# Three pairs of score banks, one bank for group sums and one for fill matmuls

## The edit

The scores go to three pairs of banks and are issued three rounds ahead in place of two. The group sums keep one bank (the seventh) for all groups, and all fills use the eighth. The exponentials and the copies follow their banks; nothing else in the program changes.

```diff
--- before.py
+++ after.py
@@ -1006,27 +1006,27 @@
     K_END = [r for r, n in FILL_END.items() if n == 2 * LATE_S - 1][0]
 
     def s_bank(r, b):
-        return PP[r % 2][:, b, :]
+        return PP[r % 3][:, b, :]
 
     def o_bank(k):
-        return PS[4 + k % 2]
+        return PS[6]
 
     def p2_pe():
         pe.wait_ge(*at("kconst", 0))
-        for r in range(min(2, NR)):
+        for r in range(min(3, NR)):
             scores(r)
         for r in range(NR):
             h, g, units = ROUNDS[r]
             pe.wait_ge(*at("exp", r))
-            if r + 2 < NR:
-                scores(r + 2)
+            if r + 3 < NR:
+                scores(r + 3)
             values(r)
             for n, i in SLOTS_AT.get(r, []):
                 fill(n, i)
 
     def fill(n, i):
 
-        x, b = FILL[n], 6 + n % 2
+        x, b = FILL[n], 7
         if i == 0:
             if x[0] == "k":
                 pe.wait_ge(*at("bxj", x[1]))
@@ -1054,7 +1054,7 @@
         K, Q = KALL[h % 2], QH[h % 2]
         new = r == 0 or ROUNDS[r - 1][0] != h
         for b in range(2):
-            claim((r % 2) * 2 + b, "exp", r, wait=r < 2)
+            claim((r % 3) * 2 + b, "exp", r, wait=r < 3)
         if new:
             pe.wait_ge(*at("k", h, 0))
             pe.wait_ge(*at("q", h))
@@ -1105,7 +1105,7 @@
         if head:
             if g == 0:
                 pe.wait_ge(*at("v", h, 0))
-            claim(4 + k % 2, "o_free", k)
+            claim(6, "o_free", k)
         if g == 1 and head:
             pe.wait_ge(*at("v", h, 1))
         if h == 0 and r == K0_LAST:
@@ -1148,7 +1148,7 @@
                     *tick("act_e", "exp48", h))
                 act.activation(out=PT[r % 4][:, 0, :], in_=s_bank(r, 0), func=AF.Exp).then_inc(*tick("act_e", "exp", r))
             else:
-                act.activation(out=PT[r % 4][:, :, 0:390], in_=PP[r % 2][:, :, 0:390], func=AF.Exp).then_inc(
+                act.activation(out=PT[r % 4][:, :, 0:390], in_=PP[r % 3][:, :, 0:390], func=AF.Exp).then_inc(
                     *tick("act_e", "exp", r))
 
     def p2_dve():
@@ -1167,7 +1167,7 @@
         normalise(47)
 
     def fill_copy(n):
-        x, ps = FILL[n], PS[6 + n % 2]
+        x, ps = FILL[n], PS[7]
         dve.wait_ge(*at("fill_ps", n))
         if x[0] == "k":
             if n >= 2:
```

## The program it belongs to

```python
def _fox_block(q, fq, qpos, k, v, fk, kpos):
    s = jnp.einsum('bqhd,bkhd->bhqk', q, k, preferred_element_type=jnp.float32) * (FOX_HEAD_DIM ** -0.5)
    s = s + jnp.transpose(fq, (0, 2, 1))[:, :, :, None] - jnp.transpose(fk, (0, 2, 1))[:, :, None, :]
    s = jnp.where(kpos[None, :] <= qpos[:, None], s, -jnp.inf)
    p = jax.nn.softmax(s, axis=-1)
    return jnp.einsum('bhqk,bkhd->bqhd', p.astype(v.dtype), v)
...
    k_all = jnp.concatenate([k_hist, k], axis=1)
    v_all = jnp.concatenate([v_hist, v], axis=1)
    F = jnp.cumsum(jnp.concatenate([lf_hist.astype(jnp.float32), logf], axis=1), axis=1)
    ob = _fox_attention(q, F[:, past:], k_all, v_all, F, past).reshape(B, T, FOX_WIDTH)
...
        mk = (mem_prompt @ w_mk[l]).reshape(B, N_MEM, MEM_HEADS, MEM_HEAD_DIM)
        mv = (mem_prompt @ w_mv[l]).reshape(B, N_MEM, MEM_HEADS, MEM_HEAD_DIM)
```

## Baseline

| | before |
|---|---|
| median of 3 runs | 3199.69 us (3197.46 to 3208.91) |
| the profiled execution | 3194.96 us |
| span of its slowest core (core 2) | 3193.9 us |
| TensorE matmuls busy | 3105.4 us (97%) |
| VectorE busy | 1428.4 us (45%) |
| ScalarE busy | 1142.1 us (36%) |
| granted TensorE clock, mean, core 2 | 0.991 |
| spans of the eight cores | 3159.7 to 3193.9 us |

### Its profile

The page is one execution under the profiler, slowest core; times in us unless marked ns, Lnnn a source line. Parts: engine busy times, 40 slices in busy tenths (PEclk is TensorE's granted clock), DMA queues, the critical chain, the costliest instruction groups (busy, mean ns, idle before and its releaser), DMA issues.

```text
span 3193.9 us, 53986 instructions; the slowest of 8 cores (3159.7 to 3193.9 us)
## 1 busy us (share of the span) xinstructions
PE 3105.4 (97%) x20137; PEld 1885.1 (59%) x20303; DVE 1428.4 (45%) x2037; ACT 1142.1 (36%) x1958; POOL 147.8 (5%) x265
## 2 busy tenths in 40 slices
PE   6999999999999999999999999999999999999998
PEld 5874655556555566666666546645666666664443
DVE  0694988503001122323223472477665656651117
ACT  0011111112211488888889522212333333330000
POOL 1101000000000001101110000000000000000000
PEclk9999999999999999999999999999999999999999
DMA  9757875665748467677897548655444334436546
GB/s 128 121 93 169 130 154 104 152 139 126 172 97 132 124 154 164 163 177 159 164 185 155 165 147 151 120 146 146 92 80 80 67 66 80 80 61 159 131 130 220
DMA packets 178863, 421.77 MB, mean 132 GB/s; under 512 B 34100, under 2 KB 113252, under 8 KB 163562
## 3 DMA queue, kind: packets, MB, share of 16 engines
q0 software_dynamic: 47648, 214.95, 37.9%
q1 hardware_dynamic: 130960, 203.35, 23.7%
HBM read 486.53 MB, written 117.29 MB: 189 GB/s over the span
## 4 chain that ended last, share of the span: by engine, by line
PE 93%; DMA 4%; issue 1%; DVE 1%; ACT 0%; another core or an unknown queue 0%; POOL 0%; SPq 0%; DVEq 0%; ACTq 0%; POOLq 0%
PE pp L201 55%; PE pp L1965 9%; PE pp L1090 8%; PE pp L1126 8%; PE pp L1463 6%; PE pp L1040 3%; DMA sb_XJ<-xk 2%; PE pp L1044 1%; DMA sb_xT<-xq 1%; PE pp L1047 1%; DMA den<-sb_OS 0%; DMA sb_WR<-wgq 0%; PE pp L1494 0%; DMA sb_VH<-vr 0%; PE pp L1961 0%
## 5 line engine op out<-in xcount | busy, mean ns | idle before, releaser
L201 PE MATMUL pp<-sb_XT,sb_WS 128*128 128x357 bf16 (+1 forms) x4992 | 761.4, 315 | 1.2 <-DVE sb_XT L1504 1.2
L1151 ACT ACTIVATE sb_PT<-pp 128x780 bf16<-128x780 f32 x768 | 624.0, 821 | 75.9 <-PE pp L1090 34.0
L201 PEld LDWEIGHTS pp<-sb_XT,sb_WS 128*128 128x128 bf16 x4992 | 485.1, 97 | 274.0 <-issue 1.3
L201 PE MATMUL pp<-sb_WV,sb_XJ 128*128 128x384 bf16 (+2 forms) x3072 | 457.3, 312 | 2.9 <-DMA sb_XJ<-xk 2.9
L1090 PE MATMUL pp<-sb_QH,sb_KALL 78*128 78x390 bf16 (+2 forms) x1920 | 388.6, 295 | 7.2 <-ACT sb_KST L512 1.1
L201 PEld LDWEIGHTS pp<-sb_WV,sb_XJ 128*128 128x128 bf16 x3072 | 301.6, 98 | 156.1 <-issue 7.1
L1126 PE MATMUL pp<-sb_PT,sb_VH 128*65 128x390 bf16 (+2 forms) x1920 | 382.2, 296 | 2.7 <-DMA sb_VH<-vr 2.1
L201 PE MATMUL pp<-sb_XJ,sb_WK 128*128 128x512 bf16 x1566 | 346.6, 380 | 8.9 <-DMA sb_XJ<-xk 7.0
L611 DVE SCALAR_TENSOR_TENSOR sb_ACC<-sb_CIN,sb_wc,sb_ACC 128x1040 f32<-128x1040 f32 x232 | 301.2, 1298 | 0.0
L201 PEld LDWEIGHTS pp<-sb_XJ,sb_WK 128*128 128x128 bf16 x1600 | 157.0, 98 | 193.8 <-issue 9.9
L1909 ACT ACTIVATE sb_CB<-sb_HB,sb_bff,sb_wff 128x1072 f32<-128x1072 f32 x88 | 112.7, 1281 | 400.0 <-DVE sb_HB L1933 400.0
(11 more groups left out here) (260 smaller groups left out, 2394.3 us busy)
## 6 DMA issues: line engine op xcount, KB each, us to landing
sb_WS<-w_up POOLq DMA_DIRECT2D x22, 2048.0 KB, 14.5
sb_XJ<-xk POOLq DMA_DIRECT2D x16, 2048.0 KB, 21.4
xkb<-sb_XJ SPq DMA_DIRECT2D x14, 2048.0 KB, 27.5
sb_BXJ<-xkb POOLq DMA_DIRECT2D x56, 512.0 KB, 6.4
vr<-sb_VST SPq DMA_DIRECT2D x16, 1040.0 KB, 23.1
sb_VH<-vr SPq DMA_DIRECT2D x60, 260.0 KB, 5.1
sb_KALL<-ktr SPq DMA_DIRECT2D x60, 257.5 KB
ktr<-sb_KST SPq DMA_DIRECT2D x50, 256.0 KB, 13.3
```

Source lines behind the costliest of these rows:

```text
L201: inst = pe.matmul(out, lhsT=l, rhs=r, start=(i == 0), stop=(i == n - 1))
L1151: act.activation(out=PT[r % 4][:, :, 0:390], in_=PP[r % 2][:, :, 0:390], func=AF.Exp).then_inc(*tick("act_e", "exp", r))
```

## On the chip

Run time went up by 1.2%.

The changed kernel takes 3242.47 us in the median of 6 runs (3226.01 to 3805.21), the kernel before beside it 3200.3 us (3197.46 to 3474.33). The ratio is 1.0116, with a 95% interval from 1.0094 to 1.0139: slower by about 37 us. (The highest values of both are of executions in which the cores of one die ran at a lower clock; the ratio leaves such runs out.) The profiled execution of the changed kernel took 3243.79 us, and its slowest core is core 4.

The account below looks back on a forecast made before the run. The prediction took TensorE to bound the attention stage, with ScalarE close behind. Stalls of 39 us, less 13 us absorbed and 8 us given back, made +18 us: 3218 us, range 3200 to 3236 us.

Parts of the forecast that it names:

- the 21 us taken off for the third score pair: Attention stage: 8 us given back from ScalarE's waits for scores, and 13 us of stalls absorbed in later rounds.
- the 3 us for copies behind VectorE's normalising: Attention stage: copies that free the single banks sometimes queue behind VectorE's normalising, costing 3 us.
- That TensorE is the limit of the stage: Attention stage: TensorE is busy 710.29 of 720 us, and later stages follow it, so its loss reaches the end in full.
- Stalls at fills of the key projection: 28 fills sharing one bank: 14 stalls of 0.42 us and 14 of 0.75 us where a copy goes first, 16 us.
- Stalls at group ends: At 48 group ends a 525 ns copy now stands between two groups: 0.33 us each, 16 us.
- Small stalls of the late part: Later rounds: 4 us at the 24 memory fills, plus the later group ends at 0.33 us each.
- What the third pair gives back, 8 us: ScalarE's 34.0 us wait for scores: 4 us back in the first 448 rounds, about 4 us in the 336 later.
- what it lets ScalarE run through, 13 us: Later rounds: three score pairs let ScalarE run through stalls, so 13 us of the 39 us are absorbed.
- 49 ns of unexplained idle time per exponential: Before ScalarE's exponentials: 37.9 us of idle time without a releaser, taken as the cost of one exponential after another.
- TensorE has slack in the later rounds: Later rounds: TensorE has slack against ScalarE, put at about 0.87 us a round, so 13 us of stalls are absorbed.

## Review

### Why the prediction was wrong

The main cause of the slowdown is TensorE standing still at PSUM banks that have no second. The stage grew from 716.1 to 757.8 us (+41.7 us, mean of eight cores), and with the two single banks alone, the scores left on two pairs, it took 756.0 us and the kernel was 1.0135 times as long as before (1.0118 to 1.0153). The way was forecast and the size was not: +18 us in place of some 37 us by the ratio, 3218 us in place of 3242.47 us, outside the range of 3200 to 3236 us. The step that failed is the 21 us taken off for the third score pair, of which at most 6.2 us were there; the 3 us for copies behind VectorE's normalising were too few as well in the changed kernel. Step by step:

- That TensorE is the limit of the stage, so that a stall there reaches the end: right. TensorE's waits for VectorE's copies went from 0.7 us to over 30 us on one core, while the exponential stayed at 821 ns.
- Stalls at fills of the key projection, 16 us: right. With only the fills put on one bank the early part of the stage, where each round has such a matmul, grew by 16.1 us on seven of eight cores. One stall is 0.51 us where only the cast stands in the way and mostly 0.77 us where a copy goes first, against 0.42 and 0.75 us foreseen.
- Stalls at group ends, 0.33 us each: right. With only the sums on one bank the early part grew by 10.0 us, over 28 group ends 0.36 us each.
- Small stalls of the late part, 4 us at the fills of the memory projections and some 7 us at the remaining group ends: right in sum. With both single banks, two score pairs, and the normalising left out, the late part took 310.3 us against 299.9 us for the kernel before without it, +10.4 us.
- Copies that queue behind VectorE's normalising, 3 us: too small in the changed kernel. Leaving out the normalising took 13.0 us from its late part (318.0 to 305.0 us) and 1.6 us from that of the kernel before, so there the term is 11.4 us. With both single banks but two score pairs the same change took only 4.9 us (315.2 to 310.3 us), which leaves 3.3 us, the size foreseen. So the term is 3 to 11 us, and why it differs is open. The prediction named the normalising (3.8 us of work in the case shown) and not the wait in front of it. VectorE waits up to 16 us for a denominator's trip through memory (a store, then a load), and in its one queue the copy that frees the bank stands behind that wait; one such case stopped TensorE for 5.11 us. The kernel before had the same wait, 16.13 us, hidden by its second bank. A stall of this length also brought the granted clock from 1.00 to 0.50 for some 11 us of work, which by estimate doubles its price. Of the 13.0 us, 8.3 us are waits of TensorE for VectorE (14.9 to 6.6 us late, mean of eight cores), and the rest fits the granted clock (0.975 with the normalising, 0.995 without). The term varies by core and by run: late parts of 309.1 to 328.0 us in the changed kernel.
- What the third pair gives back, 8 us, and what it lets ScalarE run through, 13 us: the step that failed, and the largest error. It gave back 0.9 us early (440.7 us with two pairs, 439.8 us with three) and, with the normalising left out, 5.3 us late (310.3 to 305.0 us), 6.2 us in place of 21 us. With the normalising in place nothing is seen of it: the stage took 757.8 us with three pairs and 756.0 us with two. The prediction read 49 ns of unexplained idle time per exponential as a cost of ScalarE, put it at 0.87 us a round, and concluded that TensorE has slack in the later rounds, in which stalls vanish. But ScalarE ran 15 rounds at 0.851 us each, and TensorE waited for it only 0.06 us in a round without a fill; 80 such rounds are by estimate 4.8 us, which is nearly the whole 5.3 us. ScalarE's waits for scores were there because TensorE was late with them, and the third pair didn't mend that: they rose from 34.0 to 70.0 us.

Together: 26.2 us of small stalls early, 10.4 us late, 11.4 us from the queue, less 6.2 us: 41.8 us, against 41.7 us measured. The same profiles can be taken in the other order: 26.2, 10.4 and 3.3 us with two pairs, and 1.8 us more with the third. Both are differences of the same profiles, so the agreement is by construction; only the early sum is not (16.1 + 10.0 - 0.9 = 25.2 us against 25.3 us). In either order the stalls are at least the 36.6 us of the small ones, and the third pair gives back far less than 21 us. That three rounds ahead cost time by themselves is ruled out for the early part, where the changed kernel is 0.9 us shorter than the one with two pairs. In the late part with the normalising in place the two can't be told apart (318.0 us, cores from 309.1 to 328.0; 315.2 us, cores from 310.4 to 323.1).

### What to carry to other kernels

Before a second buffer is given up, find what stands between its last use and its next in every queue that frees it: not just the copy (0.5 to 1 us here), but all waits ahead of the copy in the same in-order queue. They are in the trace already, hidden (16 us here). A deeper buffer is worth what the limiting engine itself waits for, and not what the other engine waits for (34.0 us here). Look for it in start-to-start intervals too: the list of TensorE's waits had about 1 us for ScalarE, while 0.06 us in each of 80 rounds makes about 5 us. In a trace with pipelined matmuls, size a stall by start-to-start intervals: a bracket of 0.47 us of idle time was 0.64 us lost.

### What the hardware showed that was not expected

- After 5.1 us without a matmul the granted clock was at 0.50 and came back to 1.00 after some 11 us of uninterrupted matmuls (10.00 of 10.00 us busy at 0.50). Small stalls, mostly 0.3 to 0.8 us, 27 at fills and 28 at group ends in 440 us, left the clock of the changed kernel's early part at 1.00 on every core.
- The broadcast load of a denominator, 97.5 KB, issued at 1624.96 us had a time to landing of 9.7 us in the late part, where the median over the early part of the same core was 4.9 us. The store of 1.5 KB ahead of it kept SyncE waiting for 12.5 us, so the small transfer was the longer half of the trip.
